# Six small TensorE products a slot beside the sums of values, behind the stages of a streaming encoder layer

## The edit

Behind the last stage (slots 754 to 1279) TensorE makes six products of the 128x128 identity with itself at the end of every slot, in f32. They go to the bank `wide[0][:, 0]`, which the stages no longer use; nothing reads them. Ahead of the first of them TensorE waits until every engine has ended the last stage.

```diff
--- before.py
+++ after.py
@@ -2335,7 +2335,7 @@
 
 
 
-    REFILL = 16
+    REFILL, BUSY = 16, 6
     SUMS_AT = 4
     WEIGH_AT, END_AT, FIRST, SPAN = 5, (8, 9, 11, 12, 14, 15), 12, 114
     IDS_AT = (18,) + (9,) * (TILES - 1)
@@ -2517,6 +2517,14 @@
                                  start=(at == 0), stop=(at == 31))
         last.then_inc(self.v_used, 1)
 
+    def busy(self, pe, s):
+
+        if self.K.dots_beside(s) is None:
+            if self.K.dots_beside(s - 1) is not None:
+                pe.wait_ge(self.K.stage_done, 4 * len(STAGES) * len(GROUPS))
+            for _ in range(self.BUSY):
+                pe.matmul(self.K.wide[0][:, 0, 0:P], self.K.ident[:, :], self.K.ident[:, :], start=True, stop=True)
+
     def turn_ids(self, pe, j):
 
         out = self.F.begin(pe, ("ids", j))
@@ -2534,6 +2542,7 @@
                 for i in range(P // 2):
                     if self.value_slot(i) == k:
                         self.add_values(pe, j, i)
+            self.busy(pe, s)
             yield
 
 
```

## The computation

```python
def peer_block(h, peer_wq, peer_keys, peer_u, peer_v):
    q = (h @ peer_wq).reshape(n, PEER_HEADS, 2, PEER_HALF)
    s = jnp.einsum('nhpd,hpkd->nhpk', q, peer_keys).astype(jnp.float32)
    sc, ix = lax.top_k(s, PEER_TOPK)
    ...
    top, pos = lax.top_k(cand, PEER_TOPK)
    eid = jnp.take_along_axis(cid, pos, axis=-1)
    g = jax.nn.softmax(top, axis=-1)
    act = jax.nn.gelu(jnp.einsum('nhkd,nd->nhk', peer_u[eid], h).astype(jnp.float32))
    w = (g * act).astype(h.dtype)
    return jnp.einsum('nhk,nhkd->nd', w, peer_v[eid])

def trunk_layer(x, c, ...):
    mod = jax.nn.silu(c) @ w_ada + b_ada
    h = modulate(x, sh1, sc1)
    ...
    mix = (jax.nn.sigmoid(mg_a) * branch_a + jax.nn.sigmoid(mg_b) * branch_b) @ w_o
    x = layer_norm(DN_ALPHA * x + g1[:, None, :] * mix, ln1_w, ln1_b)
    h2 = modulate(x, sh2, sc2)
    f = peer(h2, peer_wq, peer_keys, peer_u, peer_v)
    x = layer_norm(DN_ALPHA * x + g2[:, None, :] * f, ln2_w, ln2_b)
    return x, s_fin.astype(x.dtype), sbk, sbv
```

## The kernel as it stood

| | before |
|---|---|
| median of 3 runs | 4724.94 us (4722.62 to 4726.65) |
| the profiled execution: its time | 4729.1 us |
| its span | 4727.1 us |
| mean granted TensorE clock | 0.817 |
| TensorE matmuls busy | 3440.3 us (73%) |
| VectorE busy | 2749.1 us (58%) |
| GpSimd busy | 2410.8 us (51%) |
| moved by DMA | 1580.58 MB, mean 334 GB/s |

### One profiled run, no edit

How to read it: one execution, slowest core, us unless ns; L and a number is a source line. 1 busy time by engine, 2 the same in 40 slices (tenths; PEclk the granted TensorE clock), 3 DMA queues, 4 the chain that set the end, 5 groups by cost and what they waited for, 6 DMA issues and landing times.

```text
span 4727.1 us, 46578 instructions
## 1 busy us (share of the span) xinstructions
PE 3440.3 (73%) x16090; PEld 1702.7 (36%) x16090; DVE 2749.1 (58%) x6580; ACT 933.1 (20%) x2008; POOL 2410.8 (51%) x2378
## 2 busy tenths in 40 slices
PE   7989999878889798778889798897833333333355
PEld 4556755544545453334344365443400000000000
DVE  3443412789867654787676777546876576554420
ACT  3542310134423200114445322000100000000000
POOL 0000000244476655556766766465576676676665
PEclk9999999989989799889999898998955555555557
DMA  8774452688899999999999999999999999999998
GB/s 315 277 257 187 159 160 85 247 288 272 289 378 349 356 398 420 376 402 364 379 357 338 358 383 364 358 420 390 340 381 383 372 383 375 384 373 382 374 376 326
DMA packets 445319, 1580.58 MB, mean 334 GB/s; under 512 B 48328, under 2 KB 87624, under 8 KB 434720
## 3 DMA queue, kind: packets, MB, share of 16 engines
q0 software_dynamic: 340816, 1291.47, 71.1%
q1 hardware_dynamic: 100640, 278.20, 15.9%
q10 hardware_dynamic: 3632, 7.94, 0.5%
HBM read 1527.99 MB, written 49.43 MB: 334 GB/s over the span
## 4 chain that ended last, share of the span: by engine, by line
PE 40%; DVE 17%; POOL 17%; issue 12%; DMA 9%; another core or an unknown queue 2%; ACT 2%; SPq 0%; ACTq 0%; DVEq 0%; POOLq 0%
POOL peer_v_ring L2456 9%; PE wide L1852 8%; POOL peer_u_ring L2448 7%; PE bank L2516 5%; DMA peer_v_ring<-in_peer_v,expertsT 5%; DVE peer_u_ring L2618 4%; PE wide L2159 4%; PE wide L769 4%; PE wide L1408 3%; PE wide L1420 2%; PE wide L834 2%; PE bank L1852 2%; PE wide L779 1%; PE wide L844 1%
## 5 line engine op out<-in xcount | busy, mean ns | idle before, releaser
L2448 POOL DMA_INDIRECT peer_u_ring<-in_peer_u,experts x1089 | 1133.2, 1041 | 733.6 <-DVE peer_u_ring L2618 409.8
L2516 PE MATMUL bank<-peer_v_ring,peer_lone 128*32 128x512 f32 x4356 | 815.6, 815 | 886.7 <-DMA peer_v_ring<-in_peer_v,expertsT 704.1
L2456 POOL DMA_INDIRECT peer_v_ring<-in_peer_v,expertsT x1089 | 1102.1, 1012 | 601.1 <-issue 289.7
L2618 DVE SCALAR_TENSOR_TENSOR peer_u_ring<-peer_u_ring,wide 128x1024 f32<-128x1024 f32 x680 | 819.8, 1218 | 614.0 <-DMA peer_u_ring<-in_peer_u,experts 517.1
L2516 PEld LDWEIGHTS bank<-peer_v_ring,peer_lone 128*32 128x32 f32 x4356 | 109.8, 123 | 1428.8 <-issue 1346.1
L2618 DVE SCALAR_TENSOR_TENSOR peer_u_ring<-peer_u_ring,peer_h 128x1024 f32<-128x1024 f32 x409 | 491.8, 1220 | 27.7 <-SPq L283 14.5
L769 PE MATMUL wide<-hT,w_ring 128*128 128x384 f32 x768 | 270.7, 501 | 5.7 <-DVE sb_hide L2732 3.1
L2159 PE MATMUL wide<-mT,w_ring 128*128 128x384 f32 x768 | 266.4, 497 | 10.3 <-DMA w_ring<-in_weights 7.5
L1420 PE MATMUL wide<-w_ring,hT 128*128 128x256 f32 x1152 | 264.6, 387 | 4.1 <-DVE gla_v L1746 4.1
L2417 POOL MEMSET peer_lone<- 128x1087 f32 x1 | 1.0, 1004 | 488.0 <-SPq L283 488.0
L1420 PEld LDWEIGHTS wide<-w_ring,hT 128*128 128x128 f32 x1152 | 219.0, 193 | 66.5 <-issue 37.2
(11 more groups left out here) (311 smaller groups left out, 4912.9 us busy)
## 6 DMA issues: line engine op xcount, KB each, us to landing
w_ring<-in_weights SPq DMA_DIRECT2D x312, 512.0 KB
sb_kc<-in_kcT POOLq DMA_DIRECT2D x16, 2048.0 KB, 8.6
sb_vc<-in_vc POOLq DMA_DIRECT2D x16, 2048.0 KB, 9.2
peer_u_ring<-in_peer_u,experts POOLq DMA_INDIRECT x1089
peer_v_ring<-in_peer_v,expertsT POOLq DMA_INDIRECT x1089
mod_w<-in_w_ada SPq DMA_DIRECT2D x15, 1024.0 KB, 10.9
mod_w_later<-in_w_ada SPq DMA_DIRECT2D x9, 1024.0 KB, 7.4
scores<-sel_sc SPq DMA_DIRECT2D x6, 1024.0 KB
```

The lines of the kernel that those rows point to most:

```text
L2448: pool.indirect_dma_start(buffer, None, K.A["peer_u"], bass.IndirectOffsetOnAxis(ap=K.ids_of[:, j % CHOSEN, k:k + 1], axis=0)).then_inc(lo ...
L2456: pool.indirect_dma_start(buffer, None, K.A["peer_v"], bass.IndirectOffsetOnAxis(ap=K.ids_of_turned[:, j % CHOSEN, t:t + 1], axis=0)).then ...
L2516: last = pe.matmul(self.F.psum[strip:strip + 32, :], self.lone[:, mark - at:mark - at + 32], self.buffer("v", m)[0][:, c * HALF:(c + 1) * ...
L2618: dve.scalar_tensor_tensor(u, u, 1.0, h2, ALU.mult, ALU.mult, accum_out=self.dots[:, j % 2, k:k + 1]).then_inc(self.dot_done, 1)
```

## Timing with the edit

Slower: a run takes 3.4% more time than it did.

The kernel with the change takes 4881.76 us (4869.67 to 4890.15) where the kernel before takes 4723.78 us: 1.0335 times as long (95% interval 1.0322 to 1.0347), 158 us more. Its profiled execution took 4865.79 us, 137 us more than that of before.

A forecast was written before the change was run, and what follows sets the result against it. DMA queues were taken to bound the kernel up to the last dot, then TensorE in the last tile: 4545 + 8 + 243 + 13 = 4809 us, less 5, 4804. Predicted: 4805 us, between 4768 and 4850.

The forecast's parts named there:

- The step that failed: Slots 754 to 1151: TensorE needs 2.16 us a slot at full clock, about 2.5 expected, still under 2.8.
- The clock: Behind the stages, ahead of the last dot: granted clock expected at 0.85 to 0.9, about 2.5 us a slot.
- What bounds the kernel behind the stages: Behind the last stage: DMA queues bound the kernel, 0.97 of their time taken, TensorE busy 72.6 of 200 us.
- The last tile: Behind the last dot: TensorE becomes the bound, 8 us before the first pair, 243 us for pairs and products.
- The way to the other side: Sums return value buffers 0.9 us sooner a pair, last-tile products hide behind fetches: about 4695 us; chance 0.05 for faster.

## Afterwards

### Why the prediction was wrong

The prediction said 4805 us, between 4768 and 4850: slower by 80 us, all of it in the last tile (the last 128 slots, which hold no dots and 64 pairs of value rows to be summed), with the stretch from the end of the stages to the last dot unchanged or 5 us shorter. The kernel took 4881.8 us, 158 us more than before. The direction held; the size did not.

**The main cause of what is missing: beside GpSimd's indirect fetches TensorE starts the products late.** The change gives TensorE 24 more instructions a slot (one dot of VectorE). Behind the stages GpSimd starts an indirect fetch each 1.25 us unless it waits for a buffer, and then TensorE starts a product record, for stretches, only after 0.7, 1.4 or 2.8 us instead of 0.13, though the products wait for nothing: 153 us of idle time in 1,000. TensorE falls behind and keeps value buffers longer, GpSimd waits for them (194 us instead of 122 between the first dot behind the stages and the last), and the fetches of the dots behind them in GpSimd's queue come later. The dots of this stretch take 1,181 us instead of 1,106, and the last dot comes 60 us later in the trace. Of these 75 us, 46 lie in 48 of the 398 slots, where the value pairs of a tile begin; the rest is spread thinly. The cause is shown by these runs. Six products of 32x32, whose records take 24 ns when they come freely, still made the kernel 71 us slower. With half the bytes in each fetch, and DMA at 0.64, they cost 77 us. With the fetches replaced by plain loads of full size from SyncE, and DMA at 1.02, they cost nothing (4605.0 beside 4609.3 us), and the six products of 128x128 no longer delayed the last dot (1,012 us from the first dot behind the stages to the last, 1,011 without products).

**The step that failed** is the sentence that TensorE's work per slot, 2.16 us at full clock and about 2.5 at the clock to be expected, fits under a slot of 2.8 us and therefore costs nothing ahead of the last dot. As work it fits: 622 of 800 us busy at a clock of 0.99 with plain loads, with slots still shorter than 2.8. The sum took the products' time from a stretch in the stages in which 16 records came in 2.08 us and took for granted that TensorE would start them at that rate behind the stages too. What the trace of the kernel after shows there instead are 309 distances of over 0.3 us between neighbouring records of products (weight loads counted), 239 us in all, and dots that take 75 us longer. The rows of the kernel before could hardly show it: TensorE needs few instructions there before the change, 1,444 matmul records in 1,000 us against 5,270 after. The Trainium skill, "Runtime: NRT & Kernel Launch", section "Instruction fetch mechanics", says that each engine's instructions are refilled in blocks of 16 KiB over a DMA queue of its own and that this is mostly hidden. The trace agrees on the block: the instruction queue goes from 131 to 181 packets of 16 KB for 12,624 more TensorE records. It does not show these refills to be what is late: behind the stages their packets take 0.94 us each in the median, with GpSimd's full-size fetches and with plain loads alike, and of 708 long distances in the run with small products only 55 contain such a packet or follow one within 1 us.

**The clock** was forecast rightly, 0.85 to 0.9 ahead of the last dot: it was 0.88 of 2.4 GHz, and 1.00 in the last tile, where TensorE was busy in 210 of 210 us. The clock does not explain the loss: at 0.88 TensorE is still idle for 185 of 1,000 us. With plain loads the change has it at 0.99 and gains nothing by it, since the sums wait for values anyway: 178 us in 800.

**What bounds the kernel behind the stages** was named wrongly. A DMA share of 0.97 was read as the bound. With half the bytes in each fetch, and no products, the share was 0.67 and the time the same (ratio 0.9996, 0.9976 to 1.0016). The bound is GpSimd's chain of fetches: 785 fetches at 1.25 us each are 981 of the 1,106 us up to the last dot, and GpSimd waits for 122 us more, most of it for value buffers. This slip did not change the forecast time by itself, but it hid that GpSimd has little slack to make up for a buffer that comes back late.

**The last tile** was forecast rightly in sum, by two slips that nearly cancel. It was to cost about 85 us, 8 until the first pair and the rest because TensorE's own work becomes the bound of the 64 pairs. In the trace it costs 77: 31 to the first pair and 46 in the pairs. The first is larger, since twelve groups of six products, and not five, stand ahead of the first pair, and the products are late there too: with products in the last tile alone the twelve groups took 18 us, and waits for issue 10. With plain loads, where nothing is late, the way to the first pair is 16 us longer. The second is smaller for two reasons. The pairs and the products between them took 226 us and not 243, as six products take 1.47 us and not 1.56; and before the change the pairs began at 4533 and not at 4545 us, so that they took 179 us and not 168. Products in the last tile alone made the kernel 49 us slower, and products everywhere else 80 us.

**The way to the other side**, products that hide behind the fetches and sums that return buffers sooner, did not come about: a sum did become faster (658 ns a record instead of 1,057), but TensorE came to it later, and GpSimd waited 163 us instead of 113 ahead of its value fetches in 1,000 us. Where nothing is late, with plain loads, faster sums brought the last dot no nearer either (1,012 us beside 1,011).

What stays open: by what path a fetch holds up TensorE, and what else it takes. The plain loads differ from GpSimd's fetches in the engine that issues them, in the queue that they take and in their rows, which stand next to each other in HBM where the fetched ones are scattered. The Trainium skill, "DMA: Bandwidth & Descriptors", section "SWDGE vs HWDGE vs iDMA", says that GpSimd writes descriptors to rings in SBUF for its DMAs, and that DMAs issued from SyncE never touch this path. The two kinds of runs agree with a difference of that kind; which part of it holds up TensorE was not tried.

Fetches alone are not enough, either. In the stages of the kernel before GpSimd fetches too, one fetch in 2.2 us, and of 21,230 TensorE records that wait for no semaphore and follow one of the same line not one comes after more than 0.15 us of idle time, though 2,618 of them came during streams of four or more fetches 1.25 us apart. Behind the stages, with the change, a fetch comes each 1.5 us, and by the same measure 313 of 11,552 records come late, 79 of the 199 during streams of nine or more fetches. In the last tile of that kernel, from 4630 us on and with a fetch each 1.9 us, none of 3,269 does; with 32x32 products in it and a fetch each 1.6 us, 81 of 3,404 do. How closely the fetches must follow each other, and for how long, was not measured. With the same columns in a third of the instructions 32 us were left ahead of the last dot; how much of that is work and how much lateness is not separated.

### What to carry to other kernels

Instructions added to an idle engine are not free just because their work fits into its idle time: beside a dense stream of indirect fetches from GpSimd, count TensorE's instructions and keep them few and large. The same columns in a third of the instructions cost 82 us here instead of 158. A full DMA column does not show that DMA is the bound; first add up the issuing engine's own fetches, at their closest spacing, and compare the sum with the stretch. And filler work needs an end: where the stream that hid it stops, as in the last tile here, each group of it stands on the path.

### What the runs showed of the hardware

- While GpSimd starts one indirect fetch of 128 rows after the other, 1.25 us apart, TensorE starts at times only one record in 0.7 to 2.8 us. In the run with small products it is about 12 records a us (weight loads counted) where a fetch began in the last 1.3 us, and about 35 where none began in the last 3 us. Half the bytes a fetch change nothing in this (distances over 0.3 us add up to 562 us instead of 549); plain loads from SyncE at 417 GB/s leave no distance over 0.3 us in 8,539.
- It does not happen beside every fetch: none of 21,230 records in the stages, with a fetch each 2.2 us, and none of 3,269 in the last tile with the change from 4630 us on, with a fetch each 1.9 us, came after more than 0.15 us of idle time without a semaphore to wait for.
- GpSimd's indirect fetches of 512 KB and of 256 KB go out at the same pace (718 and 724 GpSimd records in 1,000 us, DMA share 0.97 and 0.67). Plain loads of 512 KB by SyncE, of rows that stand next to each other, made the kernel 2.5% faster (ratio 0.9752), at 417 GB/s instead of 377.
